# Layer 1's shift and scale sets of the modulation computed at the change of layers, its gate set in layer 0's attention

### What is the reference?

```python
silu_c = jax.nn.silu(c)
silu_cc = jax.nn.silu(c_ctx)
xc = ctx
for l in range(DEPTH):                          # DEPTH = 2
    mod = silu_c @ mod_w[l] + mod_b[l]          # mod_w: 2 x 1024 x 3072
    mod_c = silu_cc @ mod_w[l] + mod_b[l]
    x, xc = trunk_layer(x, xc, mod, mod_c, ...)

def trunk_layer(x, xc, mod, mod_c, ...):
    shift, scale, gate = jnp.split(mod[:, None, :], 3, axis=-1)
    shift_c, scale_c, gate_c = jnp.split(mod_c[None, None, :], 3, axis=-1)
    z = split_columns((rmsnorm(x, pre_g) * (1 + scale) + shift) @ w_in)
    zc = split_columns((rmsnorm(xc, pre_g) * (1 + scale_c) + shift_c) @ w_in)
    ...                                         # three branches, merged, then w_out
    x = x + gate * rmsnorm(out, post_g)
    if with_ctx_out:                            # layer 0 only
        xc = xc + gate_c * rmsnorm(out_c, post_g)
    return x, xc
```

### Which lines change?

The places of sets 3, 4 and 5 are exchanged. Set 5 now runs in the attention with set 2 (eight pairs, one every three steps); set 3 runs after the output projection, and set 4 inside `residual_sum` of layer 1, ahead of the sum of squares. ScalarE copies their rows, TensorE turns them in banks 4 and 6, and VectorE makes the columns and the gain before it needs them. Four slots are added (34 to 37), of which three lie in the memory of the small weights, so the load of layer 1's small weights waits until the pair MOD_FIRST + 6 is done. The splits of layer 1's first four input halves move from the output projection to the stretch between the squares and the scaling.

```diff
...
-MOD_START, MOD_FIRST, MOD_ALL = 8, 20, 24
+MOD_START, MOD_FIRST, MOD_ALL = 8, 16, 24
+MOD_SET = (0, 1, 2, 5, 3, 4)
...
 def mod_step(p):
-    return (p - MOD_START) * 8 // 3
+    return (p - MOD_START) * 3
...
-    s, rows_ = p // 4, p % 4
+    s, rows_ = MOD_SET[p // 4], p % 4
     at = [4 * quarter + rows_ for quarter in (2 * s, 2 * s + 1)]
...
 HIDDEN, DOWN_LATE = 5, AT["down0"] + 9
-NSLOT = 34
+NSLOT = 38
 END, MORE = 28, 5
...
         return [0, 1, 2, 3, 7, 17]
-    if k < AT["z", 1, FIRST[0]]:
+    if k < AT["m", 0, MOD_FIRST + 4]:
         return [18, 19, 20, 21, 22, 23, 24, 25]
+    if k < AT["m", 0, MOD_FIRST + 6] + 1:
+        return [34, 35, 36, 8, 37]
     if k < AT["g", 1, 0]:
-        return [0, 1, 2, 3, 7, 8, 17]
+        return [0, 1, 2, 3, 7, 17]
     if k < AT["merge", 1] + MORE:
...
           (25, AT["g", 0, 0], AT["g", 0, 0]), (26, AT["g", 0, 0], AT["g", 0, 0]),
-          *((s, AT["wout", 0] + 8, AT["wout", 0] + 1) for s in range(18, 26)), (8, AT["z", 1, FIRST[0]], AT["wout", 0] + 3),
+          *((s, AT["wout", 0] + 8, AT["wout", 0] + 1) for s in range(18, 26)), (8, AT["m", 0, MOD_FIRST + 4], AT["wout", 0] + 3),
+          *((s, AT["m", 0, MOD_FIRST + 4], AT["wout", 0] + 3) for s in range(34, 38)), (8, AT["g", 1, 0], AT["z", 1, FIRST[0]]),
           (27, AT["merge", 1] + MORE, AT["merge", 1] + 1), (28, AT["merge", 1] + MORE, AT["merge", 1] + 1),
...
                                                    even(80), *(even(103 + 4 * i) for i in range(7)), even(134), even(138),
-                                                   even(109), even(125), even(62), even(70), even(126) + 2 * LINE, even(0), even(8)]
+                                                   even(109), even(125), even(62), even(70), even(126) + 2 * LINE, even(0), even(8),
+                                                   even(88), even(92), even(96), even(52)]
         RAW = [sb(f"RAW{i}", a, HALF) for i, a in enumerate(SLOT_AT)]
...
             n.next(msq_ready, KT)
+            pool.wait_ge(halves_done, AT["m", 0, MOD_FIRST + 7])
             small_weights(1)
...
                     return
+                rows = take(7, "m", 5)
+                for p in range(MOD_FIRST + 4, MOD_ALL):
+                    mod_pair(p, rows, CV[2])
+                    if p == MOD_ALL - 2:
+                        late_turn(4, 4)
                 for k in range(KT):
+                    if k == 4:
+                        late_turn(5, 6)
                     if k % 2 == 0:
...
                 last.then_inc(sq_sum, 1)
+
+            def late_turn(s, b):
+
+                bank = take(b, "turn", s)
+                taken_out("m", s)
+                mod_turn(bank, MROW[1]).then_inc(sel_ready, 1)
...
                 def modulation_turn(s):
-                    bank = ring_take("turn", s) if s == 5 else take(2, "turn", s)
+                    bank = take(2, "turn", s)
                     taken_out("m", s)
-                    mod_turn(bank, MROW[s // 5]).then_inc(sel_ready, 1)
+                    mod_turn(bank, MROW[0]).then_inc(sel_ready, 1)
...
                 gate_block(1)
-                if l == 1:
-                    modulation_turn(5)
                 pe.wait_ge(wide_ready, 4 * (l + 1))
...
                     pe.wait_ge(cv_ready, 3)
-                    bank = take(6, "m", 5)
-                    for p in range(MOD_FIRST, MOD_ALL):
+                    bank = take(6, "m", 4)
+                    for p in range(MOD_FIRST, MOD_FIRST + 4):
                         mod_pair(p, bank, CV[2])
...
+            def late_rows(s):
+
+                b, count = where["m", s]
+                act.wait_ge(halves_done, AT["m", 0, 4 * s + 3] + 2)
+                A(MROW[1][:, :], BANK[b][:, :], ACT.Copy).then_inc(bank_free[b], 1)
+
             def residual_root(l):
...
                         A(SQ[:, k:k + 2, :], X[:, k:k + 2, :], ACT.Square).then_inc(sq_ready, 1)
-                        hi_upto(AT["z", 1, FIRST[0]] + min(3, k // 2 + 1))
+                        if k == 2:
+                            act.wait_ge(sel_ready, 7)
+                            late_rows(5)
+                        else:
+                            hi_upto(AT["z", 1, FIRST[0]] + k // 2 - (k > 0))
+                    hi_upto(AT["z", 1, FIRST[-1]])
                     residual_root(1)
...
                     elif l == 0:
-                        act.wait_ge(sel_ready, 7)
+                        act.wait_ge(sel_ready, 6)
                     for j in range(4):
...
                         A(M0[:, m, XT], bank[:, XT], ACT.Copy, scale=GPOST[:, m, 1:2]).then_inc(bank_free[b_], 1)
-                        hi_upto(k0 + min(5 + m, 7) if m < 5 else k0 + 11 + m)
+                        hi_upto(k0 + min(5 + m, 7))
                     act.wait_ge(sum_ready, n.next(sum_ready))
                     root(("ps", 0), BANK[4][:, :], RB[:, :], 0.25 / D, r1_ready)
+                    late_rows(4)
                 else:
...
                 else:
-                    lo_upto(AT["z", 1, FIRST[-1]])
+                    lo_upto(AT["z", 1, FIRST[1]])
+                    for s in (4, 5):
+                        wait(sel_ready)
+                        mod_group(MOD_SET[s], bank_of("turn", s)).then_inc(free("turn", s), 1)
+                    taken_out("turn", 4)
+                    taken_out("turn", 5)
+                    link(gain_before(1))
+                    lo_upto(AT["z", 1, FIRST[2]])
                     wait(rstd_ready)
-                    for k in range(KT + 1):
-                        if k < KT:
-                            scaled(1, k)
-                        if k > 0:
-                            lowered(1, k - 1)
+                    scaled(1, 0)
+                    lo_upto(AT["z", 1, FIRST[3]])
+                    for k in range(KT):
+                        lowered(1, k)
+                        if k < KT - 1:
+                            scaled(1, k + 1)
                 g0 = AT["g", l, 0]
...
                     dve.wait_ge(halves_done, AT["m", 0, 4 * s + 3] + 2)
-                    v.tensor_copy(MROW[s // 5][:, :], bank_of("m", s)[:, :]).then_inc(free("m", s), 1)
+                    v.tensor_copy(MROW[0][:, :], bank_of("m", s)[:, :]).then_inc(free("m", s), 1)
...
                     wait(sel_ready)
-                    mod_group(s, bank_of("turn", s)).then_inc(free("turn", s), 1)
+                    mod_group(MOD_SET[s], bank_of("turn", s)).then_inc(free("turn", s), 1)
...
-                if l == 1:
-                    mod_rows(5)
                 gate_block(0)
...
                 lo_upto(g0 + 1 + lead)
-                if l == 1:
-                    mod_columns(5)
-                    taken_out("turn", 5)
-                    gain_after(1)
                 dve.wait_ge(proj_ready, proj_at["kr", l])
...
                 if l == 0:
-                    taken_out("turn", 4)
+                    taken_out("turn", 3)
                     gain_after(0)
-                    gain_before(1)
+                    gain_after(1)
                 for f in range(32):
...
                 if l == 0:
-                    lo_upto(k0 + 18)
+                    lo_upto(k0 + 7)
                     wait(r1_ready)
```

### Where does the old version spend its time?

One profiled execution on the slowest core, in us unless ns is written; L12 is line 12 of the kernel. 1 busy time (PEld: TensorE's weight loads), 2 busy tenths in 40 slices (PEclk: granted clock), 3 DMA queues, 4 the chain that ended last, 5 costly groups with the idle time before them and its releaser, 6 DMA issues.

```text
span 1499.5 us, 24075 instructions
## 1 busy us (share of the span) xinstructions
PE 1431.8 (95%) x10000; PEld 1244.8 (83%) x10000; DVE 918.3 (61%) x1538; ACT 731.8 (49%) x1184; POOL 90.0 (6%) x125
## 2 busy tenths in 40 slices
PE   4999999999999998999999999999999989899997
PEld 2666766788887784787899999879999989899997
DVE  4454764355464527486377759778666568966642
ACT  4433333432425435444464655776445468844442
POOL 0100000000000020000000020001221000112200
PEclk9999999999999998999999999999999999999999
DMA  9533433122222251332254555434666725456661
GB/s 309 179 105 106 141 127 113 57 85 84 85 79 104 98 211 59 103 109 71 78 171 146 186 202 198 141 103 165 193 191 221 239 76 180 140 187 194 196 188 52
DMA packets 65244, 212.59 MB, mean 142 GB/s; under 512 B 6705, under 2 KB 16177, under 8 KB 65137
## 3 DMA queue, kind: packets, MB, share of 16 engines
q1 hardware_dynamic: 63808, 205.29, 41.7%
q0 software_dynamic: 1328, 5.77, 1.1%
HBM read 209.98 MB, written 1.05 MB: 141 GB/s over the span
## 4 chain that ended last, share of the span: by engine, by line
PE 84%; DVE 7%; ACT 6%; issue 1%; DMA 1%; POOL 0%; SPq 0%; ACTq 0%; DVEq 0%; POOLq 0%
PE B L681 53%; PE B L1184 7%; PE B L697 5%; PE B L871 3%; ACT WH L1385 2%; DVE WL L2015 2%; PE B L1165 1%; PE B L951 1%; PE B L1195 1%; PE B L938 1%; PE B L820 1%; PE B L821 1%; PE B L824 1%; PE B L1065 1%; PE B L709 1%
## 5 line engine op out<-in xcount | busy, mean ns | idle before, releaser
L2015 DVE TENSOR_TENSOR WL<-RAW,WH 128x1024 fp32r<-128x1024 f32 x336 | 409.9, 1229 | 291.0 <-ACT WH L1385 290.5
L681 PE MATMUL B<-XH,WH 128*128 128x256 f32 (+1 forms) x1584 | 500.6, 316 | 3.1 <-DVE ZG L2163 2.5
L681 PE MATMUL B<-XH,WL 128*128 128x256 f32 (+1 forms) x1584 | 485.1, 306 | 0.0
L681 PE MATMUL B<-XL,WH 128*128 128x256 f32 (+1 forms) x1584 | 484.8, 306 | 0.0
L1385 ACT ACTIVATE WH<-RAW 128x1024 fp32r<-128x1024 f32 x336 | 346.0, 1052 | 106.9 <-DMA RAW<-wstream 106.6
L681 PEld LDWEIGHTS B<-XH,WH 128*128 128x128 f32 x1584 | 298.8, 189 | 30.6 <-issue 8.0
L681 PEld LDWEIGHTS B<-XL,WH 128*128 128x128 f32 x1584 | 298.6, 189 | 21.2 <-issue 6.0
L681 PEld LDWEIGHTS B<-XH,WL 128*128 128x128 f32 x1584 | 298.5, 188 | 16.3
L1184 PE MATMUL B<-HH,WH 128*128 128x256 f32 x304 | 84.3, 277 | 0.0
L1184 PE MATMUL B<-HL,WH 128*128 128x256 f32 x304 | 84.3, 277 | 0.0
L1184 PE MATMUL B<-HH,WL 128*128 128x256 f32 x304 | 84.3, 277 | 0.0
(11 more groups left out here) (352 smaller groups left out, 2537.9 us busy)
## 6 DMA issues: line engine op xcount, KB each, us to landing
RAW<-wstream SPq DMA_DIRECT2D x368, 512.0 KB, 3.6
RAW<-wstream SPq DMA_DIRECT2D x32, 256.0 KB, 7.1
X<-x_t SPq DMA_DIRECT2D x4, 512.0 KB, 6.7
SW<-small POOLq DMA_DIRECT2D x2, 896.0 KB, 8.6
SW<-small POOLq DMA_DIRECT2D x2, 768.0 KB, 7.7
BT<-rel POOLq DMA_DIRECT2D x1, 1024.0 KB, 15.3
X<-consts POOLq DMA_DIRECT2D x1, 768.0 KB, 10.2
out_t<-X SPq DMA_DIRECT2D x3, 256.0 KB, 2.4
```

The lines of the kernel that those rows point to most:

```text
L681: last = mm(out, w, x, start=i == 0, stop=i == len(pairs) - 1)
L2015: v.tensor_tensor(lo_of(h), raw_of(h), hi_of(h).bitcast(f32), ALU.subtract).then_inc(lo_ready, 1)
```

### How long did it take before?

| what | before |
|---|---|
| median of 3 runs | 1496.73 us |
| the profiled execution's own time | 1501.28 us |
| its span | 1499.5 us |
| TensorE matmul busy | 1431.8 us (95%) |
| VectorE busy | 918.3 us (61%) |
| ScalarE busy | 731.8 us (49%) |
| granted TensorE clock, mean | 0.983 of full |
| DMA | 212.59 MB, mean 142 GB/s |

### What was predicted before the run?

TensorE was taken to set the pace in layer 0's attention, with idle time at the change of layers. Terms: -4.0 - 0.4 + 0.8 + 0.5 = -3.1 us, near 1493.5 us, range 1487 to 1500 us.

### Faster or slower?

The edit hardly moved the run time (-0.41%).

The kernel after takes 1490.4 us (median of 16 runs, 1489.22 to 1492.16) where the kernel before, in the same set of runs, takes 1496.82 us: a ratio of 0.9959, 95% interval 0.9947 to 0.997, or 6.4 us less. The forecast was 1493.5 us, about 3 us less than before.

What follows compares the result with a forecast made beforehand.

Steps and rivals of the forecast that it cites:

- the attention's gain: Layer 0's attention: one set's 32 matmuls (3.6 us) and its turn (1.0 us) leave busy TensorE; 4 us expected to stay.
- 0.8 us lost in front of layer 1's first columns: Change of layers: 3.6 us products, 2.0 us turns and 6.9 us sum from 571.7 end at 584.2, not 583.4 us.
- the 6.9 us that the sum needs at its cadence: Sum of squares, change of layers: 16 matmuls at 0.43 us each need only 6.9 us, against 8.8 us taken before.
- 0.5 us for the weight splits behind the root: Splits of layer 1's first weights, now between squares and root and in the scaling loop, add 0.5 us.
- layer 1's own turn: Layer 1: the turn of set 5 (1.0 us) goes, mostly hidden behind weight splits; 0.4 us gained.
- the low clock ahead of the first columns: Change of layers: the clock is low after the gap before the first columns in both kernels; no time assigned.
- The way to the other side: Change of layers: 4 MB more weights and later small weights arrive late, splits stretch the chain 8 us more, giving 1502 us.

### Why was the prediction right in direction and too small in its gain?

**The main cause.** One set of modulation products left the first layer's attention, where TensorE has no idle time, for the change of layers, where it had some. The kernel takes 1490.4 us instead of 1496.8 us, 6.4 us less, where the forecast had 3.1 us less; its range, 1487 to 1500 us, holds the measured time. The output projection behind the attention begins at 529.61 us instead of 536.03 us; less the 0.4 us that the profiles differed at 72 us already, the attention gained 6.0 us. With four pairs of products cut in the old kernel and nothing else changed it began at 531.89 us, 3.9 us sooner when 0.2 us from ahead of the attention are taken off: that share of the gain is shown by experiment where it arises. The time of that run, 1495.45 us, was only 1.9 us lower, with an interval from no gain to 6 us.

**The step that was too small: the attention's gain, forecast as 4 us, was 6.0.** The forecast took 3.6 us for a set from where 32 matmuls ran back to back, added 1.0 us for the turn, and took off 0.6 us for softmax waits. Instead, the four pairs moved the work behind them by 1.03 us for one, 2.17 us for the next two, and 1.16 us for the last: 4.4 us. The last pair itself took 1.86 us at half clock (276.00 to 277.86), but both profiles lack the same 3.4 us of full-speed clock there, so that other work took its slow place. The turn, in contrast, was worth almost nothing: the offset is 6.37 us ahead of it, at 279.68 us, and 6.42 us at the output projection. It lay in a wait for the turned probabilities, which grew from 0.5 to 1.3 us once the turn was gone. And TensorE had waited 1.2 us for VectorE's copies of modulation rows and columns at two other turns; the new spacing ended these waits, and the start times around them moved by 1.5 us. The forecast had not counted them. These three give 4.4 + 0.05 + 1.5 = 5.9 us for the 6.0 seen. The share of the waits was read from the traces and not tried by itself; with only the products cut, the waits stayed.

**Right: 0.8 us lost in front of layer 1's first columns.** The forecast set 3.6 us of products and 2.0 us of turns against the idle time and the 6.9 us that the sum needs at its cadence, and came to 0.8 us. The chain from the last column's square to the first input column went from 20.17 to 20.95 us, 0.78 us. The new kernel runs both sets, both turns and the sum without a gap from 561.68 to 577.78 us, 16.1 us; less the 3.6 us of the set that was there before, that is 12.5 us, as 3.6 + 2.0 + 6.9 had given. Its 6.9 us held only with the clock full: the 0.43 us for each matmul of the sum was read late in the old kernel's sum, where the clock was full again, and the forecast gave no reason why the new sum would have full clock from its start. It had, and this part was luck. Cutting 4.7 us of the late products gave back 1.45 us in this chain, but nothing in the median (1490.84 us against 1490.4 us), as its executions had the lower clock, 0.985 in the mean against 0.987. At the same mean clock of 0.986 it takes 1490.8 us (6 executions) against 1492.0 us (3), 1.3 us less. The late work costs little because it fills a gap.

**Right in size: 0.5 us for the weight splits behind the root.** From the root of the squares to layer 1's latent root it is 24.16 us in the profile of after and 23.56 us in the profile of before that have full clock there, 0.6 us more. Half of it is a second wait, of 0.3 us, of the first columns' matmuls for the rounded input. That the splits are what delays it was not tried. Where the clock is low in this stretch in both, 26.39 and 26.26 us, TensorE is the slower one and 0.1 us is left.

**Too small: layer 1's own turn, forecast as 0.4 us, was worth about 1 us.** It looked hidden behind weight splits, but it took a bank of the ring, so that one value projection more ran behind the gate's wait. With the turn put back in the kernel after the stretch took 12.15 us instead of 11.10 us, and the kernel 1492.25 us instead of 1490.4 us; the intervals of the two times overlap, and the 1.05 us rests on one profile of each. At the same mean clock of 0.988 the times are 1492.2 us (5 executions) and 1489.6 us (6), 2.6 us apart, so the turn may be worth more than 1 us.

**Left out: what the late products do to the clock.** The forecast held the low clock ahead of the first columns to be in both kernels, which a second profile of either kernel did not bear out, and priced no fall for or against the change. In three profiles of the old kernel the clock was at half level for part of the sum of squares, behind 2.9 or 3.1 us of idle time; in two of the new kernel, and with the turn put back, it was full. That it was full because the late products fill the idle time is not shown: with most of these products cut, 2.6 us of it came back, and the clock was full in the sum even so. It fell behind the next gap instead. The falls behind it, at the first columns and behind layer 1's gate, vary from execution to execution. The executions are listed with their mean granted clock: 0.9857 over 25 of before, 0.9873 over 16 of after. Among those at 0.987, before takes 1496.4 us (8 executions) and after 1490.9 us (6), 5.5 us less; at 0.986 it is 1497.05 us (6) and 1492.04 us (3), 5.0 us less. The few at 0.989 are only 1.1 us apart (1491.4 us, 2 executions, against 1490.4 us, 1). So some 5 us of the 6.4 do not hang on how often the clock falls, and about 1 us goes with the higher mean clock. The parts agree: 6.0 - 0.8 - 0.6 + 1.0 = 5.6 us. How often each later fall comes in either kernel stays open; two and three profiles are too few for it.

The way to the other side that the forecast named, weights and small weights that come late at the change of layers, did not come about. DMA moves these 4 MB at about 400 GB/s while the output projection runs, TensorE ran without a wait from 561.68 to 577.78 us, and the small weights, asked for at 568.16 us instead of 559.03, were copied at 580.39 us, 27 us ahead of their use at 607.60 us.

### What carries over to other kernels?

Move fixed work from a stage in which TensorE never idles into a gap of a norm's chain, and price it by how far the work behind it moves, not by how long it takes itself: a pair of products took 1.86 us at half clock, but moved what follows by 1.16 us, since the kernel without it had the same fall of the clock and other work ran slowly in its place. Ask of small work in a gap what it holds, and not only how long it runs: a turn of about 1.0 us in a wait was free in one stage, and cost 1.05 us in another since it took a bank of a ring of three. And take more than one profile before a few microseconds are put down to a line: three profiles of one kernel differ here by 5 us in span.

### What did the runs show of the hardware?

Around the change of layers the granted clock fell from 2.4 to 1.2 GHz behind idle gaps of TensorE of 1.7 to 3.1 us, but not behind each of them: after the same 3.1 us wait for the first block of layer 1's input it was 0.50 in the first profile of after and 1.00 in the second, and the fall came behind the next gap, 2.3 us, instead. Between 266 and 272 us it fell in every profile behind waits of only 0.7 and 0.4 us. Between 564 and 632 us the first profile of before lost 8.6 us of full-speed clock (the shortfall of PEclk from 1, summed over windows of 2 us), the second 3.4 us, the first profile of after 3.4 us, the second 1.7 us. The Trainium skill, "TensorE: Matmul & The Clock Gate", Part 1, calls the number of slow matmuls at a kernel's start run-variable for one and the same kernel. The three profiles of before show such a spread in the middle of a kernel too, with spans from 1495.2 to 1500.3 us.

Eight matmuls of 592 ns each at four column positions were done in 0.99 us, and with 32 columns in about 0.27 us. Matmuls of the same 512 columns over the whole array, in the sum of squares, followed each other every 0.43 us. The Trainium skill, "TensorEngine Tiling (Array Packing)", Key Properties, says that tiles at different places work in parallel, and the trace agrees: eight at 0.43 us would take an estimated 3.4 us one after another.
